# A two-model fp32 program on one core: w_out in pieces of row tiles, and the norms woven into the last products

### What does this kernel compute?

```python
def hybrid_layer(x, norm_g, w_in, ...):            # model 1, twice
    h = rms_norm(x, norm_g)
    proj = h @ w_in                                # 1024 x 8704
    ...                                            # a, c, r: three branches
    merged = g[:, :, 0] * (branches[0] @ w_branch[0])
    for i in range(1, N_BRANCH):
        merged = merged + g[:, :, i] * (branches[i] @ w_branch[i])
    return x + (merged @ w_out).astype(x.dtype)

def rms_norm(x, g=None):
    y = xf * lax.rsqrt(jnp.mean(xf * xf, axis=-1, keepdims=True) + EPS)

def swiglu(h, w_gu, w_down):                       # model 2: before and after its mixer
    gate, up = jnp.split(h @ w_gu, 2, axis=-1)
    return (jax.nn.silu(gate) * up) @ w_down       # 2816 x 1024
```

### What does the change do?

It touches four things. (1) w_out is loaded in pieces of two row tiles of the matrix (256 rows, all 1024 columns), like down's, and multiplied by 512-wide matmuls into banks 4 to 7. Steps `wo` 0, 1 and 2 are put between the last branch steps. (2) The last piece of wo (`wl`) and of down (`dl`) is done quarter by quarter, and each quarter is added to x when it is ready. (3) The next norm is cut into steps `sq` (square of a quarter, on ACT), `rs` (variance on DVE, root and diagonal on POOL, for one row tile), `norm` and `nl` (low half), and woven into the quarters; the first dense products wait for each pair of low halves only. The final norms are cut in the same way, and the output is stored by quarters. (4) Down stands one pair later behind gate-up. The layer lists of an engine are joined by `program`; `par` and its copy go, parameters are read from their table. A split whose place would fall between the quarters and the norm goes ahead of the quarters (one) or behind the norm.

```diff
 def norm_steps(m):
-    return [("norm", m, t, half) for t in range(TT) for half in range(2)]
+    return ([("sq", m, i) for i in range(3)] + [("rs", m, 0), ("sq", m, 3), ("rs", m, 1)]
+            + [("norm", m, 0, 0), ("norm", m, 0, 1), ("norm", m, 1, 0), ("nl", m, 0, 0), ("norm", m, 1, 1),
+               ("nl", m, 1, 0), ("nl", m, 0, 1), ("nl", m, 1, 1)])
+def woven(quarters, then):
+    return ([s for i in range(3) for s in (quarters[i], then[i])] + [then[3], quarters[3]] + then[4:])
-LAST_BRANCH = [("br", 2, 0), ("br", 2, 1), ("ms", 0), ("br", 2, 2), ("ms", 1), ("br", 2, 3), ("ms", 2), ("ms", 3)]
+LAST_BRANCH = [("br", 2, 0), ("br", 2, 1), ("ms", 0), ("br", 2, 2), ("ms", 1), ("wo", 0), ("br", 2, 3), ("ms", 2),
+               ("wo", 1), ("ms", 3), ("wo", 2)]
+WO_LAST = [("wl", i) for i in range(4)]
...
-        if j >= 3 and j % 2:
-            out.append(("dn", f, (j - 3) // 2))
-    return out + [("hs", f, FT - 1), ("dn", f, DOWNS - 1)]
+        if j >= 5 and j % 2:
+            out.append(("dn", f, (j - 5) // 2))
+    return out + [("hs", f, FT - 1), ("dn", f, DOWNS - 2)]
...
+BEFORE2 = norm_steps(0) + ffn_steps(0) + woven(down_last(0), norm_steps(1))
+AFTER2 = LAST_BRANCH + woven(WO_LAST, norm_steps(2)) + ffn_steps(1) + down_last(1)
...
+            for lo, hi in ends:
+                if lo <= here <= hi and first[p] > hi:
+                    here = lo if here == lo and ("split", lo) not in splits_at else hi
+                    splits_at.setdefault(("split", lo), [])
...
-                return [("w_out" if blk == 0 else "w_out_2", 0, KD, 256 * piece[1], 256, 0, 256)]
+                return [("w_out" if blk == 0 else "w_out_2", 256 * piece[1], 2, 0, DM, 0, DM)]
...
+            def wo_quarter(L, q, i, kks):
+                t, h = i // 2, i % 2
+                w = weights_split(L, ("wo", q), 2, DM)
+                for kk in kks:
+                    k = 2 * q + kk
+                    mm = in_parts(bank_of(L, ("wo", 0), i)[:, :], both(h_parts, k, slice(t * P, (t + 1) * P)),
+                                  both(w, kk, slice(h * 512, (h + 1) * 512)), start=(k == 0), stop=(k == KD - 1))
+                return mm
             def wo(L, q):
-                step = ("wo", q)
                 arrived(L, ("wo", q))
+                pe.wait_ge(*m_low(L, q + 1))
...
+                for kk in range(2):
+                    for i in range(4):
+                        mm = wo_quarter(L, q, i, (kk,))
+                mm.then_inc(wo_used.sem, 1)
...
-            def h_ready(L, m):
-                pe.wait_ge(*x_low(L, 4 * m + 4))
+            def h_ready(L, m, t=1):
+                return {0: x_low(L, 4 * m + 1 + t), 4: x_low(L, 4 * m + 3 + t)}
...
+            def norm_sums(L, m, i):
+                t, cols = i // 2, slice(512 * (i % 2), 512 * (i % 2) + 512)
+                act.wait_ge(*x_ready(L, m, i))
+                act.activation(squares[:, t, cols], xv[:, t, cols], ACT.Square, scale=DM ** -0.5,
+                               accum_out=x_ss[:, i:i + 1]).then_inc((end_ss if m == "end" else ss_done).sem, 1)
...
+            def root_of_x(L, m, t):
...
+                    pool.wait_ge(*var_done(L, 2 * m + t + 1))
+                    link(tt(x_rstd[:, one], x_var[:, one], neg_half[:, 0:1], ALU.pow))
+                    tt(diag[:, t], ident, x_rstd[:, one].to_broadcast([P, P]), ALU.mult).then_inc(diag_done.sem, 1)
```

More of the change, by code:

```diff
@@ L127 @@
     + [("br", 1, jp) for jp in range(4)] + [("br", 0, 0), ("RFT", 0), ("RF2", 1), ("br", 0, 1), ("br", 0, 2), ("RFT", 1), ("br", 0, 3)]
-    + LAST_BRANCH + [("wo", q) for q in range(4)]
+    + LAST_BRANCH + WO_LAST
 )
@@ L278, in piece_of @@
         return ("wo", step[1])
+    if k == "wl":
+        return ("wo", 3)
+    if k == "dl":
+        return ("down", step[1], DOWNS - 1)
     if k == "u":
@@ L357, in __init__ @@
         splits_at, splits = {}, []
+        entry = steps.index(("nl", 0, 1, 1))
+        starts = [i for i, s in enumerate(steps) if s in (("wl", 0), ("dl", 0, 0), ("dl", 1, 0))]
+        ends = [(i - 1, max([j for j in range(i, min(i + 20, len(steps))) if steps[j][0] in ("nl", "wl", "dl")]))
+                for i in starts]
         for m, p in enumerate(self.split):
@@ L389, with program @@
 PLANS = [Plan(0, STEPS1, lambda engine, splits=(): [], []), Plan(1, BEFORE2, mixed, AFTER2)]
+LAYERS = [(blk, l) for blk in range(2) for l in range(DEPTH)]
+def program(engine):
+    out = []
+    for n, L in enumerate(LAYERS):
+        order = PLANS[L[0]].order[engine]
+        start, stop = order.index(("nl", 0, 1, 1)) + 1, len(order) - 4
+        head = [(L, s) for s in order[:start]]
+        into = [s for s in head if s[1][0] == "split"], [s for s in head if s[1][0] != "split"]
+        if n == 0:
+            out += head
+        elif L[1]:
+            out += into[0] + woven(quarters, into[1])
+        else:
+            end, first = [(LAYERS[n - 1], s) for s in END], into[1]
+            out += into[0] + woven(quarters, end[:8]) + first[:2] + end[8:] + [first[3], first[2]] + first[4:]
+        out += [(L, s) for s in order[start:stop]]
+        quarters = [(L, s) for s in order[stop:]]
+        assert [s[0] for L, s in quarters] == ["dl" if L[0] else "wl"] * 4
+    return out + woven(quarters, [(L, s) for s in END])
+END = ([("sq", "end", i) for i in range(3)] + [("rs", "end", 0), ("sq", "end", 3), ("xn", 0), ("xn", 1), ("rs", "end", 1),
+       ("xn", 2), ("xn", 3)])
 def shape_constants():
@@ L1489, in _ @@
             }
-            def layer(L):
-                seen.clear()
-                for step in PLANS[L[0]].order["PE"]:
-                    if step[0] in parts:
-                        parts[step[0]](L, *step[1:])
             for b in range(8):
@@ L1504, in _ @@
             mm.then_inc(setup_pe.sem, 1)
-            layers(pe, 0, layer)
-            layers(pe, 1, layer)
+            for L, step in program("PE"):
+                if step[0] in parts:
+                    parts[step[0]](L, *step[1:])
         @block.scalar
@@ L1766, in _ @@
             }
-            def layer(L):
-                act_chain.layer(act, L)
-                for step in PLANS[L[0]].order["ACT"]:
-                    part = (parts1, parts2)[L[0]].get(step[0])
-                    if part:
-                        part(L, *step[1:])
-                act_chain.end()
-            def last_norm(blk):
-                act.wait_ge(*x_new((blk, DEPTH), 0))
-                for t in range(TT):
-                    act.activation(squares[:, t], xv[:, t], ACT.Square, scale=DM ** -0.5,
-                                   accum_out=x_ss[:, t:t + 1])\
-                       .then_inc(end_ss.sem, 1)
             for name, table, dst, n in (("attn_subln_g", par1, PAR1["subln"], A_V),
```

370 lines of the change are left out of this document (162 added, 208 removed).

### What does the profiler show before the change?

One profiled execution on the slowest core, in us unless ns is written; L12 is line 12 of the kernel. 1 busy time (PEld: TensorE's weight loads), 2 busy tenths in 40 slices (PEclk: granted clock), 3 DMA queues, 4 the chain that ended last, 5 costly groups with the idle time before them and its releaser, 6 DMA issues.

```text
span 2268.2 us, 36493 instructions
## 1 busy us (share of the span) xinstructions
PE 2115.9 (93%) x15804; PEld 2003.2 (88%) x15804; DVE 1204.8 (53%) x1513; ACT 872.4 (38%) x1220; POOL 199.8 (9%) x218
## 2 busy tenths in 40 slices
PE   4999989999969998999999899899979999998998
PEld 4999979899869988899998899899978999988997
DVE  4475344574445556754525455555558555354554
ACT  3444124443124444644412343344436443323442
POOL 0300003000000000411111000000004111110000
PEclk9999999999989998999999999999989999999999
DMA  5454544454436553332224466465534332234663
GB/s 179 151 170 150 162 136 149 149 168 149 144 107 186 186 186 112 118 111 76 93 94 130 130 186 186 134 188 184 186 109 135 112 94 75 79 122 134 186 185 122
DMA packets 359574, 320.60 MB, mean 141 GB/s; under 512 B 9867, under 2 KB 333944, under 8 KB 359416
## 3 DMA queue, kind: packets, MB, share of 16 engines
q1 hardware_dynamic: 357640, 317.79, 44.5%
q10 hardware_dynamic: 1776, 0.48, 0.1%
HBM read 317.20 MB, written 1.05 MB: 140 GB/s over the span
## 4 chain that ended last, share of the span: by engine, by line
PE 88%; DVE 5%; ACT 2%; DMA 2%; issue 1%; POOL 0%; ACTq 0%; DVEq 0%; SPq 0%; POOLq 0%
PE banks L992 23%; PE banks L993 23%; PE banks L994 23%; PE banks L987 7%; PE banks L1020 2%; PE banks L1011 2%; PE banks L1393 2%; PE banks L1401 1%; ACT ring_high L1515 1%; PE banks L1405 1%; DVE scratch L1817 1%; DMA ring<-in_w_out 1%; DVE ring_low L1817 1%; ACT gates L1523 1%; DVE hT_low L1817 1%
## 5 line engine op out<-in xcount | busy, mean ns | idle before, releaser
L1817 DVE TENSOR_TENSOR ring_low<-ring,ring_high 128x2048 fp32r<-128x2048 f32 x272 | 624.5, 2297 | 399.3 <-ACT ring_high L1515 397.9
L992 PE MATMUL banks<-h_high,ring_high 128*128 128x256 f32 x2752 | 792.6, 288 | 14.1 <-DVE hT_low L1817 14.1
L993 PE MATMUL banks<-hT_low,ring_high 128*128 128x256 f32 x2752 | 783.1, 285 | 0.0
L994 PE MATMUL banks<-h_high,ring_low 128*128 128x256 f32 x2752 | 782.9, 284 | 0.0
L1515 ACT ACTIVATE ring_high<-ring 128x2048 fp32r<-128x2048 f32 x272 | 518.8, 1909 | 260.7 <-PE banks L994 192.2
L992 PEld LDWEIGHTS banks<-h_high,ring_high 128*128 128x128 f32 x2752 | 532.7, 194 | 20.1 <-DVE hT_low L1817 15.3
L993 PEld LDWEIGHTS banks<-hT_low,ring_high 128*128 128x128 f32 x2752 | 532.9, 194 | 1.4
L994 PEld LDWEIGHTS banks<-h_high,ring_low 128*128 128x128 f32 x2752 | 532.3, 193 | 0.0
L1515 ACT ACTIVATE scratch<-banks 128x512 f32<-128x512 f32 (+3 forms) x302 | 138.6, 483 | 373.5 <-PE banks L994 143.6
L992 PE MATMUL banks<-ring_high,h_high 128*128 128x256 f32 x896 | 264.6, 295 | 18.8 <-DVE hT_low L1817 18.8
L993 PE MATMUL banks<-ring_low,h_high 128*128 128x256 f32 x896 | 258.7, 289 | 0.0
(11 more groups left out here) (188 smaller groups left out, 1938.7 us busy)
## 6 DMA issues: line engine op xcount, KB each, us to landing
ring<-in_w_in SPq DMA_DIRECT2D x122, 1024.0 KB, 5.0
ring<-in_ffn_w_gu SPq DMA_DIRECT2D x176, 512.0 KB, 4.7
ring<-in_ffn_w_down SPq DMA_DIRECT2D x44, 1024.0 KB, 4.9
ring<-in_w_out SPq DMA_DIRECT2D x16, 1024.0 KB, 5.1
ring<-in_w_branch SPq DMA_DIRECT2D x12, 1024.0 KB, 4.9
ring<-in_w_br_mla SPq DMA_DIRECT2D x4, 1024.0 KB, 5.1
ring<-in_w_br_fox SPq DMA_DIRECT2D x4, 1024.0 KB, 4.9
ring<-in_w_br_dn SPq DMA_DIRECT2D x4, 1024.0 KB, 5.0
```

The lines of the kernel that those rows point to most:

```text
L992: pe.matmul(acc, lhs[0], rhs[0], start=start, stop=False)
L993: pe.matmul(acc, lhs[0], rhs[1], start=False, stop=False)
L994: return pe.matmul(acc, lhs[1], rhs[0], start=False, stop=stop)
L1817: return dve.tensor_tensor(o, i0, i1, op)
```

### What were the times without the change?

| | before |
|---|---|
| median of 3 runs | 2262.36 us |
| profiled execution | 2270.27 us, its span 2268.2 us |
| TensorE, matmuls busy | 2115.9 us, 93% |
| DVE / ACT / POOL busy | 53% / 38% / 9% |
| mean granted clock | 0.972 of full speed |
| DMA | 320.6 MB, 141 GB/s |

### Faster or slower?

Run time went down by 3.9%.

The changed kernel takes **2176.37 us** (median of three runs, 2172.82 to 2180.93), against 2262.36 before. The ratio is 0.961, with a 95% interval of 0.9575 to 0.9654. The forecast was 2173, range 2158 to 2210. The profiled execution took 2180.93 us for a span of 2179.1; that is 89.3 less than the profiled execution of before, and the medians differ by 86.0.

A forecast was written before the change was run, and what follows sets the result against it. TensorE's own time plus the places where it stands was taken as the bound. Gains of 41.8 + 3.6 + 4 + 21.7 + 14.6 + 1 + 3 = 89.7 from 2262.4 gave 2172.7 us, said as 2173; range 2158 to 2210.

The forecast's parts named there:

- six ordinary norms: Stretches from a stage's last product to the next first dense product, outside the one between models: gain 41.8 us, bounds 20 and 46.
- clock behind the norms: First 10 us of dense work after norms: clock stays at 2.4 GHz in rather more than half, gain 3.6 us.
- between the models: Special stretch between the two models: first norm product at about 12.3 instead of 15.5, gain 4 us, bounds 2 and 8.
- wo: Four wo stages: wider matmuls and first pieces between the last branch steps, gain 21.7 us, bounds 10 and 26.
- down: End of each first feed-forward: down one step later removes the 4.81 us stall and slow matmuls, gain 14.6 us.
- start and tail: Kernel's ends: start gains about 1 us, tail falls from 9.80 to 6.8, gain 3 us.
- 2.5 us "for norms that still meet a slow clock or a DVE queue with a weight split in front": Deduction within the six ordinary norms, from a gain of 44.3 to 41.8 us.
- rival (b): Weights late at wo's last piece or next stage's first: 5.5 us in four stages, or twice; 2194 to 2216 us, chance 0.15.
- rival (c): Split in front waits for the last product, all six norms stay serial: gain 44, 2218 us, chance 0.07.
- Rival (a): Clock drops at every norm: norm products cost 2.7 us more in each of six, gain 70, 2192 us, chance 0.2.
- the 4 us taken off for that: wo: 1 us per stage taken off because the last piece's load and split had a tight cover, 10.0 under 10.9 us.
- Rival (d): Feed-forward's body: split on ACT blocks a needed hidden half, up to 4.81 us per down piece; 2283 at 2.5 each, chance 0.03.

The follow-up runs named there:

- the three steps: Constant TensorE products added to the kernel with three edits together (0.9536): in the norms 0.9526, also in three more gaps 0.9509, two groups moved into the real gaps 0.9482.

### Why was the prediction right, and where it was not?

**The sum held, by errors that cancel.** Term by term, in the profiled execution, forecast and measured gain in us:

| term | forecast | measured |
|---|---|---|
| six ordinary norms | 41.8 | 34.1 (84.3 to 50.2) |
| clock behind the norms | 3.6 | 7.5 (five times the 1.5 of the forecast) |
| between the models | 4 | 4.2 |
| wo | 21.7 | 21.8 (128.4 to 106.6) |
| down | 14.6 | 14.5 |
| start and tail | 4 | 5.2 |
| sum | 89.7 | 87.3 |

The spans differ by 89.1, so 1.8 us are in no term. A clock that the forecast did not count makes 1.4 of it: the dense work behind the stretch between the models ran at 0.84 before (75 records in 10.49 us) and at 1.00 after (87).

**Norms.** The working was right to 0.3 us where nothing stood in the way (5.60 for 5.9, 6.78 for 6.8), POOL's two steps included (0.56 and 0.40 for 0.5 and 0.46). The step that failed is the 2.5 us "for norms that still meet a slow clock or a DVE queue with a weight split in front". I had seen the split ahead of the quarters and asked when its data arrive, not what it makes wait in DVE's queue. It stands in four of six norms and costs 1.25 in each, and the dips that happened to fall there 1.4 more: 10.7 in place of 2.5. Moving the split gave 6.8 in all four. So rival (b), "twice that where the split also holds the sums", had the mechanism, but at up to 11 us per stage instead of 1.25 (and its upper end, 2216 us, lay outside the range, which the forecast does not say); rival (c) had the same one in its extreme form.

**Clock.** In the profiled execution no dense work behind a norm was slow, so 7.5 and not 3.6. But the dips had been inside the norms instead, and in the second execution of the same kernel most of these were absent. Norms and clock together are 45.4 forecast, and 41.6 and 45.9 in the two executions: where the dips fall differs between executions of one kernel, so a forecast of this term cannot be closer than that. Rival (a), a dip at every norm, happened in four of six, but such a norm loses 1.4 and not 2.7: the clock was low in it for 3.4 us, not for all of its products.

**Between the models.** 20.26 against 20.5. Here too the transfer was the bound, as the rows said; taking it away was worth another 6.3, which the forecast had left lying.

**wo.** The stalls were 1.42, 0.77, 1.19 and 1.14 us, and 5.7 in all with the slower work right behind them, where I had 1.2, 1.0 and nothing in the second model, 2.5 in all. What I missed in the second model, in the changed kernel's third wo stage:

```profile
1188.62 1.92 ACT L1590 ACTIVATE ring_high<-ring 128x2048 fp32r<-128x2048 f32 x1 [6.69 <-DMA ring<-in_w_out]
1190.44 0.61 ACT L1590 ACTIVATE h_high<-hT 128x512 fp32r<-128x512 f32 x1
1190.57 2.29 DVE L1871 TENSOR_TENSOR ring_low<-ring,ring_high 128x2048 fp32r<-128x2048 f32 x1 [2.20 <-ACT ring_high L1590]
1192.78 0.68 DVE L1871 TENSOR_TENSOR hT_low<-hT,h_high 128x512 fp32r<-128x512 f32 x1
1193.61 0.47 PE L1051 MATMUL banks<-ring_high,h_high 128*128 128x512 f32 x1 [1.19 <-DVE hT_low L1871]
```

The split of the last piece stands on ACT, and then on DVE, in front of the merged half that the next piece needs. It is the mechanism of the norms again. TensorE waited for no piece's weights themselves, so the 4 us taken off for that were not needed. The two errors cancel. (The 115.5 of before is 0.9 too long, since its windows start at the last branch product's start; the table counts both kernels from the last product of the last but one branch step to wo's last, added up over the four stages and with the last branch step, which costs the same in both, left in.) The reason that I gave for the gain, products between the last two branch steps, is wrong: without them the stage is 5.3 us shorter over the four. Right for the number, wrong for the cause.

**Ends.** The tail gained 3.1 (9.80 to 6.68), as forecast. The start gained 2.1 and not 1: behind the first norm the same dense product starts at 39.47 in place of 41.57.

**Down.** The last piece of each first feed-forward, which the earlier trace rows show slow and behind a stall, in windows of the changed kernel:

```profile
818.60:824.15 5.55, 5.55 (x25) 4.27 (x23) 3.39 (x3) 2.38 (x2) 0.00 (x0) 1.00 0.60 189
1589.40:1594.89 5.49, 5.49 (x25) 4.21 (x23) 3.40 (x3) 2.39 (x2) 0.00 (x0) 1.00 0.61 191
```

TensorE is busy throughout, at full clock. The lag is shown as the cause, and the cover of one whole piece is enough. Rival (d), the same block inside the feed-forward, did not come: the wait for hidden halves is gone from the list.

### What carries over to other kernels?

When work is interleaved with another stage's, read each engine's own queue: a long step that waits for something else, put in front of short steps that are due one by one, turns them into a row. Cutting the pieces along the dimension in which their input becomes ready can make interleaving by hand unnecessary. A gap that is too short to be worth removing may still be worth filling with spare work of TensorE, but only inside the gap: the same products ahead of it cost what they take.

### What was not expected of the hardware?

- Two executions of one kernel differ in where TensorE's clock falls: in four norms, or in one. Their times are nearly the same (2180.93 and 2180.50), but by chance: the second had 9.0 us less at 1.2 GHz and took 3.3 us less from TensorE's first product on, and its chip waited 2.9 us longer for the first parameters.
- Constant products in the gaps (178 records in the norms, 318 in all) took the time at 1.2 GHz from 30.9 to 7.8 us. By time alone only the three steps together are resolved: 0.9536 to 0.9482, intervals apart.
- The wait for the first parameters was 15.9 to 16.2 us on some chips and 18.9 to 19.8 on two others.
